# A gated convolution MLP on eight cores: GpSimd's residuals behind VectorE's, and the last but one tile gated ahead of the last convolution

### What is the reference?

```python
def _conv_ffn(h, w_up, conv_w, conv_b, w_down, rows):
    u = h @ w_up
    a, g = u[..., :FF_HIDDEN], u[..., FF_HIDDEN:]
    ...
        a = _conv2d_3x3(a, conv_w, conv_b, rows)
    return (jax.nn.gelu(a, approximate=True) * g) @ w_down
...
x = x + mod_x[:, 5] * _conv_ffn(hx, w_up[l], ff_conv_w[l], ff_conv_b[l], w_down[l], rows)
...
return _rmsnorm(x, final_g)
```

### Which lines change?

Three edits. In VectorE's loop the gating of tile 20 comes ahead of the convolution of tile 21, as in all other rounds. With that, `u_low(20)` runs inside the convolution of tile 21. And GpSimd waits, for a tile whose predecessor is VectorE's, until that one's residual is done. ScalarE's order (`u_round` ahead of `hi_split`) is as it was.

```diff
             lo_split(TILE["g", 3])
             n = TILE["d", 0]
             for f in range(FT):
-                if f == FT - 2:
-                    grid_conv(f + 1)
                 gated(f)
-                if f + 2 < FT:
+                if f + 1 < FT:
                     grid_conv(f + 1, f)
                 else:
                     u_low(f)
@@ GpSimd's lo_split
                 if n >= N_W or not LO_POOL[n]:
                     return
                 pool.wait_ge(hi_ready, n + 1)
+                if n > TILE["d", 0] and not LO_POOL[n - 1]:
+                    pool.wait_ge(*lo_done(n - 1))
                 width = LO_PART if n < TILE["a", 0] else KT
```

### Where does the old version spend its time?

How to read it: one execution, slowest core, us unless ns; L and a number is a source line. 1 busy time by engine, 2 the same in 40 slices (tenths; PEclk the granted TensorE clock), 3 DMA queues, 4 the chain that set the end, 5 groups by cost and what they waited for, 6 DMA issues and landing times.

```text
span 790.9 us, 16927 instructions; the slowest of 8 cores (770.8 to 790.9 us)
## 1 busy us (share of the span) xinstructions
PE 727.1 (92%) x5368; PEld 685.7 (87%) x5368; DVE 526.1 (67%) x999; ACT 431.0 (54%) x918; POOL 373.8 (47%) x360
## 2 busy tenths in 40 slices
PE   3779999999999779999999999999999898899994
PEld 3778999999988669988999999999989697798893
DVE  3477876332386856457654675458658669999995
ACT  4588644444635455646565465646634265666652
POOL 1026256554153415046324434137446477899992
PEclk8789999999999989999999999999999988999998
DMA  8977446646134756361344444353484555678740
GB/s 252 291 242 210 137 163 206 194 159 197 48 109 37 77 185 128 93 143 63 99 143 76 126 129 125 91 124 106 139 237 163 175 186 194 245 246 263 258 167 28
DMA packets 37783, 123.60 MB, mean 156 GB/s; under 512 B 4476, under 2 KB 8752, under 8 KB 37696
## 3 DMA queue, kind: packets, MB, share of 16 engines
q1 hardware_dynamic: 37088, 120.83, 52.2%
q0 software_dynamic: 544, 1.65, 0.9%
q10 hardware_dynamic: 64, 0.03, 0.0%
HBM read 121.94 MB, written 0.56 MB: 155 GB/s over the span
## 4 chain that ended last, share of the span: by engine, by line
PE 57%; DVE 15%; issue 13%; DMA 7%; ACT 5%; POOL 2%; DVEq 1%; ACTq 1%; SPq 0%; POOLq 0%
PE ps L581 16%; PE ps L583 15%; PE ps L582 15%; DMA w_raw<-in_wts 5%; PE ps L756 3%; DMA a_bc<-a_rows 2%; POOL w_lo L1820 2%; ACT w_hi L955 1%; DVE cv_a L1743 1%; DVE cv_b L1743 1%; PE ps L767 1%; DVE w_lo L1279 1%; PE ps L740 1%; DVE k_t L1441 1%; PE ps L768 1%
## 5 line engine op out<-in xcount | busy, mean ns | idle before, releaser
L1820 POOL TENSOR_TENSOR w_lo<-w_raw,w_hi 128x256 fp32r<-128x256 f32 x252 | 220.4, 906 | 278.2 <-ACT w_hi L955 278.2
L581 PE MATMUL ps<-h_hi,w_hi 128*128 128x256 f32 (+2 forms) x640 | 200.6, 313 | 1.1 <-POOL w_lo L1820 1.1
L582 PE MATMUL ps<-h_lo,w_hi 128*128 128x256 f32 (+2 forms) x640 | 196.2, 306 | 0.0
L583 PE MATMUL ps<-h_hi,w_lo 128*128 128x256 f32 (+2 forms) x640 | 196.1, 306 | 0.0
L955 ACT CAST w_hi<-w_raw 128x1024 fp32r<-128x1024 f32 x110 | 114.5, 1047 | 41.9 <-DMA w_raw<-in_wts 26.6
L581 PEld LDWEIGHTS ps<-h_hi,w_hi 128*128 128x128 f32 x640 | 121.8, 190 | 7.5 <-issue 1.4
L582 PEld LDWEIGHTS ps<-h_lo,w_hi 128*128 128x128 f32 x640 | 121.8, 190 | 5.5
L583 PEld LDWEIGHTS ps<-h_hi,w_lo 128*128 128x128 f32 x640 | 121.6, 190 | 5.7
L1279 DVE TENSOR_TENSOR w_lo<-w_raw,w_hi 128x1024 fp32r<-128x1024 f32 x47 | 61.2, 1303 | 43.5 <-ACT w_hi L955 42.5
L962 ACT ACTIVATE w_raw<-w_raw,cs 128x128 f32<-128x128 f32 x256 | 78.4, 392 | 4.1 <-DMA w_raw<-in_wts 4.1
L581 PE MATMUL ps<-w_hi,h_hi 128*128 128x256 f32 x240 | 67.8, 283 | 0.0
(11 more groups left out here) (297 smaller groups left out, 1792.4 us busy)
## 6 DMA issues: line engine op xcount, KB each, us to landing
w_raw<-in_wts SPq DMA_DIRECT2D x179, 512.0 KB, 5.2
f_raw<-in_wts SPq DMA_DIRECT2D x32, 512.0 KB, 5.6
x_in<-in_x SPq DMA_DIRECT2D x4, 512.0 KB, 8.2
x_in<-in_x SPq DMA_DIRECT2D x1, 2048.0 KB, 11.1
m_bc<-m_rows SPq DMA_DIRECT2D x16, 128.0 KB, 10.3
a_bc<-a_rows SPq DMA_DIRECT2D x16, 128.0 KB, 13.5
x_in<-in_ctx SPq DMA_DIRECT2D x1, 1024.0 KB, 7.7
x_win<-in_x POOLq DMA_DIRECT2D x1, 1024.0 KB, 8.9
```

What stands on the lines that cost most here:

```text
L581: mm(dst, s_hi, m_hi, start=first, stop=False)
L582: mm(dst, s_hi, m_lo, start=False, stop=False)
L583: return mm(dst, s_lo, m_hi, start=False, stop=last)
L1820: ins = gp.tensor_tensor(slots(n)[1][:, part], gates_raw(n)[:, part], slots(n)[0][:, part].bitcast(F32), ALU.subtract)
```

### How long did it take before?

| | us |
|---|---|
| median of 3 runs | 794.78 |
| profiled execution, its time | 792.48 |
| its span (core 7, the slowest; the others 770.8 to 788.0) | 790.9 |
| TensorE busy | 727.1 (92%) |
| VectorE busy | 526.1 (67%) |
| ScalarE busy | 431.0 (54%) |
| GpSimd busy | 373.8 (47%) |

### What was expected?

The prediction took VectorE and GpSimd taking turns to set the FFN loop's round, its rate hardly changing. It summed 3 us at the start and 2 at the end to 5 us saved: 790 us, range 785 to 796.

### Did it help?

Change in run time: -0.93%.

The changed kernel took 784.53 us (median of 11 runs, 782.49 to 836.1), the kernel before 792.38 us beside it (11 runs, 787.16 to 853.68): ratio 0.9907, 95% interval 0.9885 to 0.9929. In some runs of several kernels one die ran slower as a whole; the medians in this document include these runs, the ratios leave them out.

What follows compares the result with a forecast made beforehand.

Steps and rivals of the forecast that it cites:

- The two take turns, and the pieces add up: FFN loop before: VectorE's residual and GpSimd's two tiles run in turn, 1.2 + 2 x 2.4 = 6.0 us of a 6.14 round.
- The start: VectorE through at about 661.8 instead of 666.3: Residual at 658.81, 7.51 us before: with its turn first, VectorE finishes at about 661.8; TensorE's 1.99 us wait hangs on it.
- TensorE gets 3 of it: Start of the loop: GpSimd gains some 2 us, TensorE at most 3.7; with nearly 3 us of finished tiles, 3 taken.
- the steady rate hardly changes: Later FFN loop rounds: GpSimd's round stays 1.2 + 4.8 us plus a handover of 0.1 to 0.2, against 6.14 before.
- 2 us at the end: Loop's end, tile 20 gated earlier: of the 2.24 us wait about 1 us gained, perhaps 1 us more of halved clock.
- The way to the other side (797 us): FFN loop: GpSimd waits behind a whole convolution, rounds grow 0.2 us over 18 rounds, TensorE lacks split tiles: about 797 us.

### Why was the prediction right in its direction and too small in its size?

The prediction forecast 790 us, 5 us less than the 794.78 us then known for the kernel before, in a range of 785 to 796. Measured side by side the gain was 0.93%, or 7 us. From 794.78 us that ratio gives 794.78 x 0.9907 = 787.4 us, inside the range. The changed kernel's own median, 784.53 us, lies 0.5 us below it; the kernel before, too, had a lower median in 11 runs (792.38) than in the first 3.

Some terms for what follows. A residual is what the high part leaves of a weight tile; in the loop VectorE makes one a round and GpSimd two. A core that lost a turn has a long stretch, the others a short one. The stretch reaches from the loop's first gating to the first use of its finished sums on VectorE.

**Main cause, stated outright.** In each round of the loop the residuals of VectorE and of GpSimd exclude each other, one whole instruction at a time. On three of the eight cores VectorE's residual was passed over by GpSimd's back-to-back tiles in the second round: 7.5 us for a tile that takes 1.2 alone. That core then ran every later round but the last two in 6.14 us instead of 5.74, because the late residual delayed the gating, that the rounding on ScalarE, and that the high part GpSimd was waiting for; this ring of waits adds up to 6.13 us. A core with the lost turn spent 129.5 to 130.6 us in the stretch, the others 118 to 119.5, and the slowest core is the time. Making GpSimd wait for VectorE's tile puts all eight cores at 122.6 to 123.4. The wait alone, without the reorder, gave 122.8 to 124.3 on all cores and 0.9949 of the time; the reorder alone left four cores at 128.4 to 129.5 and gave 1.0003. With both the ratio was 0.9907. That the ring keeps the long form alive is shown by a kernel with one high part taken out of it (made a round earlier) and no new wait of GpSimd's: three cores still lost the turn, but on core 0 the next round took 5.20 us and the later ones 5.72 to 5.78, and the kernel took 0.9879 of the time.

**"The two take turns, and the pieces add up": the turns were right, the sum was not what sets the pace before.** Every residual of VectorE's ends 1.08 to 1.09 us behind an end of GpSimd's. But GpSimd's two tiles with VectorE's turn inside take only 2.4 + 3.4 = 5.8 us; the rest of the 6.14 was GpSimd's idle time in the ring, mostly 0.36 to 0.43 us at a time, and five cores without it ran at 5.74. For the new order a round of 1.2 + 4.8 + 0.1 to 0.2 us was forecast; it measured 6.01, with 4.8 us of tiles and 1.23 us of waiting, handover included.

**"The start: VectorE through at about 661.8 instead of 666.3": right.** The residual took 2.87 us instead of 7.51, and the round with the stall shrank from 10.95 to 6.31 us, 4.6 us. That TensorE's wait of 1.99 us and the lower clock behind it hang on this was right too: from 665 to 690 us TensorE was busy for 22.33 us at a granted clock of 0.93 before, and for 25.00 at 1.00 after. There was luck in this: the 7.51 us were put down to GpSimd working off tiles, and why VectorE was passed over here and let in elsewhere was not asked.

**"TensorE gets 3 of it": the term that was too small.** The sum took 3 us of the start, by what GpSimd gains and by the finished tiles in reserve. Counted from the first gating, the three tiles of GpSimd's behind the stall did come only 1.2 to 2.1 us earlier, as forecast, but in the account of the stretch below nothing of the 4.6 us is lost again. The prediction also wrote "the steady rate hardly changes": 6.14 to 6.01 us is little for one round but 2.1 us over the 17 rounds behind the stall (104.36 to 102.24 us, core 7 before, core 0 after, gatings 2 to 19). That term was put at nothing.

**"2 us at the end": the gap as forecast, the size not settled.** The gap did move behind tile 20 and reappeared as 2.09 us ahead of tile 21. What the reorder is worth beside the wait is 0.7 us in the stretch's mean of one execution and 1.65 us in the medians (784.53 against 786.18), and the intervals of the two ratios, 0.9885 to 0.9929 and 0.9920 to 0.9977, meet. In the stretch, most of it came through the clock: with the wait alone the two cores on which the clock stayed up took 122.78 and 122.83 us, only 0.1 to 0.2 more than the best with both, the other six 123.5 to 124.3; with both, the clock stayed up on five cores. With the wait alone, on core 2, the last products took 0.63 us each behind a gap of 2.25 us; after the change they took 0.40 on the slowest core, whose granted clock was 1.00 from 766 to 774. Where the granted clock was 0.50, the level of 1.2 GHz, a product took 0.63; where it was 1.00, that of 2.4 GHz, 0.40. The Trainium skill ("TensorE: Matmul & The Clock Gate", section "What's actually happening") says that a clock gate goes by how busy TensorE has been lately. The slow products shown here stand behind a gap, which agrees, but on five of eight cores after the change a gap of the same place brought no lower clock.

From core 7 before to core 0 after, the stretch shrank by 130.23 - 122.64 = 7.59 us, and its terms are 4.64 (first two rounds) + 2.12 (17 rounds behind) - 0.26 (last two rounds, 7.94 to 8.20) + 1.09 (from the last gating to the sums, 3.43 to 2.34). The spans of the two cores differ by more, 790.9 against 781.2; 1.5 us of that is that core 0's loop began earlier, ahead of anything that the change touches.

**What was not seen at all: only three of the eight cores had the stall.** The forecast read the slowest core as if it were the kernel. The page before even shows the spread, 770.8 to 790.9 us. This step is the one that failed; the time came out near because the slowest core is what is timed. On the other five cores the change is a loss of 3 to 5 us (118.0 to 119.5 against 122.6 to 123.4): GpSimd, never idle there before, now waits 1.23 us a round, while VectorE's turn had cost it only about 1.0 (a tile of 3.4 instead of 2.4 us). With GpSimd's wait in the second round alone six cores kept 118 to 120 us, and that loss was gone on them; two lost a turn in the fifth round, took 129 us, and the kernel's ratio was 0.9908, no better than with the wait in every round.

**The way to the other side (797 us)**, in which GpSimd waits each round, the rounds grow by 0.2 us and TensorE runs out of split tiles, did not happen: the rounds did grow by 0.27 us against the 5.74 of the short stretches, but not against the 6.14 of the slowest core.

**Open.** What decides whether VectorE is let in at a boundary: in the second round of the kernel before, the request came 1.757 to 1.775 us ahead of a boundary on the five cores that were let in, and 1.767 to 1.778 us ahead on the three that were not, so this lead doesn't decide it. And whether the 5.74 us of the short form are GpSimd's sum (2.4 + 3.4) or TensorE's: both were busy without a pause there (25.00 of 25.00 us from 690 to 715 on core 3 before).

### What carries over to other kernels?

Before a term is worked out for the slowest core, look at the same group of rows on the others: where the same code takes two lengths, that is what has to be explained first. A wait that only rules out the bad case can cost every core a little: here 0.27 us a round against the good case. Two engines that exclude each other should be ordered by the program where one of them issues back to back; or feed the one that runs dry from something that depends less on the other. High parts one tile further ahead left the lost turns in place, and the kernel took 0.9879 of the time (4 runs, 0.9844 to 0.9915); whether that is better than the wait's 0.9907 is not shown.

### What did the runs show of the hardware?

- A waiting VectorE residual was let in at the first end of a GpSimd instruction in 852 of 864 cases. In the other 12 it was passed over at two boundaries between GpSimd's instructions and ended 1.08 to 1.09 us after GpSimd ran dry: 7.35 to 7.58 us for a residual of 1.22 in three kernels, 5.87 to 6.37 us in the one with the high parts further ahead.
- It happened in the second or in the fifth round of the profiled executions and in no other: on 3 cores of 8 before, 4 with the reorder alone, 2 with the single wait, 3 with the high parts further ahead, and on none of the 16 cores with the wait in every round.
- One stall of 4.7 us changed the pace of the rounds behind it (5.74 to 6.14 us) through a ring of waits over three engines, and taking one high part of 1 us out of that ring undid this.
